# The ninth block's squared rows transposed by DMA in place of TensorE

## The chip, the cores and the metric

One Trainium2 chip, all 8 of its cores, each with its own share of the batch and no traffic between them. The metric is the device time of one launch in microseconds, taken on the slowest core.

## The reference, cut to what matters

One layer of a hybrid decoder: a combined input projection, sliding-window attention and a causal convolution side by side, an output projection, and then the MLP in which the change lies, followed by a last RMSNorm.

```python
def sq_relu_mlp(h, g, w_up, w_down):
    a = jax.nn.relu(jnp.einsum('btd,df->btf', rms_norm(h, g), w_up))
    return jnp.einsum('btf,fd->btd', a * a, w_down)
```

The model width is 2048, the hidden width of the MLP 8192. A core has 1152 rows of h in nine blocks of 128: eight of a prompt and the ninth of sampled tokens.

## The kernel before, in words

The MLP runs in NCH = 8 slices (s_) of 1024 hidden columns. A slice has two up tiles (ft = 0, 1) of 512 columns and two down tiles. Weights lie in two buffers W0 and W1 of 2 MB in bf16; POOL asks for the tiles in order (pool_load_w, L1588), each as soon as the last product that reads its buffer is done. The first up tile of a slice is asked for in the middle of the downs of the slice before, the second up tile when these downs are done, the first down tile when the pairs of the first up tile are done, the second down tile behind the pairs of the second.

The normed rows, transposed, lie in xT2, A11 to A22 are quarters of it for the first eight blocks. For an up tile TensorE first computes the ninth block (pe_up9, L688): 16 matmuls with the block's rows stationary, so that the result stands in PSUM with rows on the partitions. Then come two pairs (pe_pair, L715), which compute the first eight blocks by a scheme of Strassen's kind with seven products of eight matmuls each, with the weights stationary, so that these results stand with hidden columns on the partitions, as the downs need them in AM. VectorE prepares differences of weight quarters (TB0 to TB3, dve_T, L1410) for the next pair inside the present one (dve_pair, L1442), and adds and squares the products' sums; ScalarE copies sums out of PSUM (act_pair, L971).

The ninth block alone has to be turned. ScalarE takes its relu into r9 (L969), VectorE squares that into o9 (dve_sq9, L1428), TensorE transposes o9 in four steps of 128 columns into PSUM bank 7 (pe_tr9, L700), behind the second product of the first pair, and ScalarE copies the bank into AM (L988). This is done for 15 up tiles: all but the first of slice 0, which is computed another way. The downs of the slice (pe_down, L753) read AM, the ninth block first.

In dve_pair of the second pair of the first up tile (ft = 0, j = 1) the first instruction is dve_T for the next up tile, which waits for the load of that tile (wwait); behind it on VectorE stand the additions of the same pair, and TensorE's last product of that pair waits for the one into Q5 (s_t22).

SP's queue carries the small transfers and, within the MLP, three copies from one HBM tensor to another: of ck_raw (nks), cv_raw (nvs) and st_raw (ncs). Each stands behind a wait for a weight tile (L1715 to L1720), and what is issued on SP is issued in the order written.

Of the kernel before, what the change touches and what calls it, by code (L numbers as in the profile page):

```python
# [8 lines left out]
AF = mybir.ActivationFunctionType  # L9
# [11 lines left out]
def build_nc():  # L21
# [36 lines left out]
    with es:  # L58
# [4 lines left out]
        def alloc(name, shape, dtype, at=None):  # L63
            n = 1
            for s_ in shape[1:]:
                n *= s_
            nbytes = n * mybir.dt.size(dtype)
            off = cur[0] if at is None else at
            assert off % 32 == 0
            assert off + nbytes <= top, (name, off, nbytes, top)  # L70
            t = nc.alloc_sbuf_tensor_at(name, list(shape), dtype, offset=off)
            offs[name] = off
            if at is None:
                cur[0] = off + _a32(nbytes)
            return t

        def sem(name):
            return es.enter_context(nc.semaphore(name))
# [23 lines left out]
        ident = alloc("ident", [128, 128], BF16)  # L102
# [39 lines left out]
        AM = alloc("AM", [128, 8, 1152], BF16, at=offs["ATc"])  # L142
# [7 lines left out]
        o9 = alloc("o9", [128, 512], BF16, at=offs["masks"] + 4096)  # L150
# [13 lines left out]
        def pbf(i):  # L164
            return PB[i][:].bitcast(BF16)[:, 0:512].rearrange("p (j t) -> p j t", j=4)
# [97 lines left out]
        s_dm = sem("s_dm")  # L263
# [14 lines left out]
        s_xm = sem("s_xm")  # L278
        s_xr = sem("s_xr")
        s_xq = sem("s_xq")  # L280
        s_xt = sem("s_xt")
        s_xe = sem("s_xe")
        s_dh = sem("s_dh")
        d_y = sem("d_y")

# [2 lines left out]
        NCH = 8  # L288
# [22 lines left out]
        def downs(s_):  # L311
            return DOWN if s_ < NCH - 1 else LAST
# [13 lines left out]
        def pair(s_, ft, j):  # L326
            return 4 * s_ + 2 * ft + j - 2


        def xtile(s_, ft):  # L330
            return 2 * s_ + ft - 1
# [87 lines left out]
        def evd_after(n):  # L419
            return 2 * (n + 1) if n < 10 else 20 + n - 9  # L420
# [4 lines left out]
        def wwait(e, t):  # L425
            e.wait_ge(d_w[t % 2], wcount[t])
# [270 lines left out]
                               start=(kc == 0), stop=(kc == 15))  # L697
            ins.then_inc(s_xm, 1)

        def pe_tr9(e, s_, ft):  # L700
            e.wait_ge(s_xq, xtile(s_, ft) + 1)
            if xtile(s_, ft) >= 1:
                e.wait_ge(s_xe, xtile(s_, ft))
            if s_ >= 1:
                e.wait_ge(s_dh, 36 * s_ - 2)
            for c in range(4):
                ins = e.transpose(pbf(7)[:, c, :], o9[:, c * 128:(c + 1) * 128], ident[:])
            ins.then_inc(s_xt, 1)

        def pe_product(e, bank, wt, act, first, last):  # L710
            for kc in range(8):
                ins = e.matmul(PB[bank][:], wt[:, kc, :], act[:, kc, :], start=(first and kc == 0), stop=(kc == 7), skip_group_check=True)  # L712
            ins.then_inc(s_pp, 1)

        def pe_pair(e, s_, ft, j):  # L715

            g, k = pair(s_, ft, j), (T_MLP + ft) % 2
            a, c, b = ABANK[g % 2], CBANK[g % 2], BBANK[g % 2]
            if g >= 2:
                e.wait_ge(s_r21, g - 1)  # L720
            else:
                e.wait_ge(s_ur, 12)
                e.wait_ge(s_evd, evd_after(18))
                e.wait_ge(s_eva, eva_after(18))
            pe_product(e, a, quad(k, 0, 0, j), A11, True, False)
            e.wait_ge(s_T[0], g + 1)
            e.wait_ge(s_S[0], 2)
            if g >= 2:
                e.wait_ge(s_t12, g - 1)
            pe_product(e, c, TB[0], SA[0], True, False)  # L730
            if j == 0:
                pe_tr9(e, s_, ft)
            e.wait_ge(s_T[1], g + 1)
            e.wait_ge(s_S[1], 2)
            e.wait_ge(s_r1, g + 1)
            pe_product(e, a, TB[1], SA[1], False, False)
            e.wait_ge(s_S[2], 2)
            e.wait_ge(s_q5, g + 1)
            pe_product(e, c, quad(k, 1, 1, j), SA[2], False, True)
            e.wait_ge(s_T[2], g + 1)  # L740
            e.wait_ge(s_S[3], 2)
            e.wait_ge(s_r2, g + 1)
            pe_product(e, a, TB[2], A21, False, False)
            if g >= 2:
                e.wait_ge(s_t11, g - 1)
            if s_ >= 1:
                e.wait_ge(s_dh, 36 * s_)
            pe_product(e, b, quad(k, 1, 0, j), A12, True, True)
            e.wait_ge(s_T[3], g + 1)
            e.wait_ge(s_t22, g + 1)  # L750
            pe_product(e, a, TB[3], A22, False, True)

        def pe_down(e, s_, i):  # L753
            dg, b = downs(s_)[i]
            n = 36 * s_ + i
            tile = dtile(s_, i)
            last = pair(s_, 1, 1) + 1
            wwait(e, tile)
            if i == 0:
                e.wait_ge(s_xe, xtile(s_, 1) + 1)  # L760
                if s_ == 0:
                    e.wait_ge(s_ua, 12)
            elif i == 2:
                e.wait_ge(s_c11, last)
                e.wait_ge(s_c12, last)
            elif i == 10:
                e.wait_ge(s_c22, last)
                e.wait_ge(s_c21, last)
            if i >= 4:
                e.wait_ge(s_dh, n - 3)  # L770
            elif i == 0:
                e.wait_ge(s_xr, xtile(s_, 1) + 1)
            elif i >= 2:
                e.wait_ge(s_t11, last)
            Wt = W[tile % 2][:].rearrange("p (c u) n -> p c (u n)", u=2)
            for c in range(8):
                ins = e.matmul(PB[DB[i % 4]][:], AM[:, c, (b - 1) * 128:b * 128],  # L777
                               Wt[:, c, (dg % 2) * 512:(dg % 2) * 512 + 512], start=(c == 0), stop=(c == 7))
            ins.then_inc(s_dm, 1)
# [191 lines left out]
        def act_pair(e, s_, ft, j):  # L971
            g = pair(s_, ft, j)
            a, c = PB[ABANK[g % 2]], PB[CBANK[g % 2]]
            e.wait_ge(s_pp, 7 * g + 1)
            if g >= 1:
                e.wait_ge(s_c11, g)
            e.activation(out=U1[:], in_=a[:], func=AF.Copy).then_inc(s_r1, 1)
            e.wait_ge(s_pp, 7 * g + 2)
            if g >= 1:
                e.wait_ge(s_c22, g)  # L980
            else:
                e.wait_ge(s_ua, 12)
            e.activation(out=Q5[:], in_=c[:], func=AF.Copy).then_inc(s_q5, 1)
            if j == 0:
                e.wait_ge(s_xt, xtile(s_, ft) + 1)
                if s_ > 0:
                    e.wait_ge(s_dm, 36 * s_)
                e.activation(out=AM[:, 4 * ft:4 * ft + 4, 1024:1152], in_=pbf(7), func=AF.Copy).then_inc(s_xe, 1)  # L988
            e.wait_ge(s_pp, 7 * g + 3)
            if g >= 1:  # L990
                e.wait_ge(s_c12, g)
            e.activation(out=U2[:], in_=a[:], func=AF.Copy).then_inc(s_r2, 1)
            e.wait_ge(s_pp, 7 * g + 7)
            if g >= 1:
                e.wait_ge(s_c21, g)
            e.activation(out=R21[:], in_=a[:], func=AF.Relu).then_inc(s_r21, 1)  # L996
# [431 lines left out]
        def dve_sq9(e, s_, ft):  # L1428
            u = xtile(s_, ft)
            e.wait_ge(s_xr, u + 1)  # L1430
            if u >= 1:
                e.wait_ge(s_xt, u)
            e.tensor_tensor(out=o9[:], in0=r9[:], in1=r9[:], op=ALU.mult).then_inc(s_xq, 1)

        def dve_relu2(e, s_, src, fb, half_, ready, done, g):
# [221 lines left out]
        def sp_shift(e, c, quarters=(0, 1, 2, 3)):  # L1657
# [3 lines left out]
            for q in quarters:  # L1661
                for a_ in range(4):
                    e.dma_start(out=MT[32 * a_:32 * a_ + 32, q, :],  # L1663
                                in_=UT[c % 2][32 * q:32 * q + 32, 2 + a_:1666 + a_]).then_inc(d_m, 16)

        def sp_h(e, dg, b0, b1, sem_):
            e.dma_start(out=h[:, dg, b0 - 1:b1 - 1, :], in_=xin[b0 * 128:b1 * 128, dg * 512:(dg + 1) * 512].rearrange(
                "(b p) n -> p b n", p=128)).then_inc(sem_, 16)

        def sp_program(e):  # L1670
# [41 lines left out]
            sp_h(e, 3, 1, 10, d_h[3])  # L1712
            e.wait_ge(s_lm, 6)
            e.dma_start(out=gbc[:], in_=gains_d[1].partition_broadcast(128)).then_inc(d_gbc, 16)
            wwait(e, T_MLP + 2)  # L1715
            e.dma_start(out=nks_o[:, 0:120, :], in_=ck_raw[:, 8:128, :]).then_inc(d_raw, 16)
            wwait(e, T_MLP + 4)
            e.dma_start(out=nvs_o[:, 0:120, :], in_=cv_raw[:, 8:128, :]).then_inc(d_raw, 16)
            wwait(e, T_MLP + 6)
            e.dma_start(out=ncs_o[:, 0:22, :], in_=st_raw[:, 8:30, :]).then_inc(d_raw, 16)  # L1720
            e.wait_ge(s_pp, 7 * 30)
            e.dma_start(out=gbc[:], in_=gains_d[2].partition_broadcast(128)).then_inc(d_gbc, 16)
            for k in range(8):
# [4 lines left out]
                            in_=hb(b)).then_inc(d_y, 16)  # L1728
# [144 lines left out]
```

## Time and profile before

| | |
|---|---|
| median of 3 runs | 1484.56 us (1482.52 to 1487.12) |
| profiled execution | 1482.5 us |
| its span, slowest core (core 7) | 1481.0 us |
| spans of the cores | 1472.8 to 1481.0 us |
| busy: PE, DVE, ACT, POOL | 97%, 53%, 23%, 6% |
| matmuls of the downs (L777) | 520.8 us of PE's busy time |

The span is the time from the first to the last instruction of a core. Busy time is a mean over stages: the MLP takes the stretch from about 520 us to the end. Queue q0 has POOL's loads, which cast on the way, q1 what SP and ScalarE issue.

### The profile page before, as it was taken

Reading aid. Unit: us, or ns where it says so; the run is one execution under the profiler, and the core shown is the slowest. Engines: PE = TensorE matmul, PEld = TensorE weight load, DVE = VectorE, ACT = ScalarE, POOL = GpSimd, SP = SyncE. Lnnn points to the kernel's source line nnn. Section 1 sums busy time; section 2 is a strip of 40 time slices with the busy share of each in tenths; the row PEclk is TensorE's granted clock in tenths of the full one; section 3 lists DMA queues with packets and bytes.
Section 4 is the critical chain, followed back from the end, with each engine's and each line's share of the span. In section 5 each row is a group of like instructions: output and inputs, shape, how many; then the busy total and the mean of one; then the engine's idle time right before and its main releaser. Section 6 shows DMA issues by size and latency. Waiting matters only on the chain.

```text
span 1481.0 us, 24482 instructions; the slowest of 8 cores (1472.8 to 1481.0 us)
## 1 busy us (share of the span) xinstructions
PE 1431.1 (97%) x8280; PEld 691.0 (47%) x8280; DVE 781.2 (53%) x1442; ACT 336.6 (23%) x730; POOL 81.5 (6%) x85
## 2 busy tenths in 40 slices
PE   5999999999899999999999999999999999999997
PEld 3544545555344454444444444444444444444443
DVE  4722677777285765445445445445435435534556
ACT  4722322322354531011002002002101101100245
POOL 0010000000000000000000000000000000000042
PEclk9999999999999999999999999999999999999999
DMA  9985572835953336564354346334533543345346
GB/s 281 202 129 71 95 109 59 147 73 105 295 152 58 58 58 126 84 126 97 65 90 74 58 62 110 58 57 76 95 58 57 91 80 58 57 82 89 58 101 240
DMA packets 95912, 149.59 MB, mean 101 GB/s; under 512 B 4273, under 2 KB 59313, under 8 KB 93393
## 3 DMA queue, kind: packets, MB, share of 16 engines
q0 software_dynamic: 76048, 91.85, 39.4%
q1 hardware_dynamic: 19090, 54.80, 12.1%
q8 instruction: 73, 1.20, 0.3%
q10 hardware_dynamic: 656, 1.38, 0.3%
q14 instruction: 45, 0.37, 0.1%
HBM read 215.61 MB, written 15.99 MB: 156 GB/s over the span
## 4 chain that ended last, share of the span: by engine, by line
PE 90%; DMA 3%; DVE 3%; issue 2%; ACT 1%; SPq 1%; DVEq 0%; ACTq 0%
PE pb L777 25%; PE pb L712 19%; PE sc L777 8%; PE pb L670 8%; PE pb L456 6%; PE sc L712 5%; PE pb L499 4%; PE pb L511 4%; PE pb L696 3%; PE pb L684 2%; DMA xs<-xin 1%; DMA h<-xin 1%; PE pb L537 1%; SPq L1663 1%; PE sc L439 1%
## 5 line engine op out<-in xcount | busy, mean ns | idle before, releaser
L777 PE MATMUL pb<-W,AM 128*128 128x512 bf16 x1728 | 384.7, 379 | 0.0
L777 PEld LDWEIGHTS pb<-W,AM 128*128 128x128 bf16 x1728 | 169.1, 98 | 203.9
L1477 DVE TENSOR_TENSOR h<-h,pb 128x512 f32<-128x512 f32 x216 | 148.5, 687 | 201.2 <-PE pb L777 201.1
L777 PE MATMUL sc<-W,AM 128*128 128x512 bf16 x576 | 136.1, 379 | 0.0
L969 ACT ACTIVATE r<-pb 128x512 f32<-128x512 f32 x15 | 9.0, 597 | 478.0 <-PE pb L696 478.0
L712 PE MATMUL pb<-xT,TB 128*128 128x512 bf16 x480 | 113.4, 379 | 0.0
L456 PE MATMUL pb<-W,xT 128*128 128x512 bf16 x416 | 94.0, 379 | 1.3 <-ACT xT L868 1.0
L777 PEld LDWEIGHTS sc<-W,AM 128*128 128x128 bf16 x576 | 56.4, 98 | 68.0
L1477 DVE TENSOR_TENSOR h<-h,sc 128x512 f32<-128x512 f32 x72 | 49.5, 688 | 67.5 <-PE sc L777 67.5
L712 PE MATMUL pb<-xT,W 128*128 128x512 bf16 x360 | 85.0, 379 | 0.0
L712 PE MATMUL pb<-SA,TB 128*128 128x512 bf16 x360 | 85.0, 379 | 0.0
L1385 DVE TENSOR_TENSOR h<-h,pb 128x512 f32<-128x512 f32 x72 | 49.0, 685 | 51.1 <-PE pb L670 40.2
L712 PEld LDWEIGHTS pb<-xT,TB 128*128 128x128 bf16 x480 | 47.0, 98 | 56.6
L499 PE MATMUL pb<-xT,W 128*128 128x384 bf16 (+1 forms) x384 | 71.9, 343 | 0.9 <-ACT QT L899 0.9
L670 PE MATMUL pb<-W,QT 128*128 128x512 bf16 x288 | 66.1, 389 | 5.5 <-DVE h L1385 5.4
L924 ACT ACTIVATE Pb<-sc,negm 128x128 bf16<-128x128 f32 (+1 forms) x144 | 42.9, 380 | 114.6 <-DVE negm L1279 108.8
L511 PE MATMUL pb<-xT,W 128*128 128x384 bf16 (+1 forms) x384 | 68.2, 331 | 0.0
L670 PE MATMUL pb<-W,ATc 128*128 128x512 bf16 x288 | 63.3, 379 | 0.2
L1425 DVE TENSOR_TENSOR TB<-W 128x1024 bf16<-128x1024 bf16 x60 | 41.2, 687 | 39.2 <-PE pb L712 29.3
L996 ACT ACTIVATE R<-pb 128x512 f32<-128x512 f32 x30 | 17.9, 597 | 189.0 <-PE pb L712 189.0
L456 PEld LDWEIGHTS pb<-W,xT 128*128 128x128 bf16 x416 | 39.5, 98 | 44.6 <-issue 1.9
L857 ACT ACTIVATE sqscr<-h 128x512 bf16<-128x512 f32 x72 | 45.3, 630 | 49.6 <-DVE h L1477 28.1
(190 smaller groups left out, 1628.3 us busy)
## 6 DMA issues: line engine op xcount, KB each, us to landing
W<-w_up POOLq DMA_DIRECT2D x16, 2048.0 KB, 15.4
W<-w_down POOLq DMA_DIRECT2D x16, 2048.0 KB, 14.7
MT<-UT SPq DMA_DIRECT2D x120, 104.0 KB, 2.4
xs<-xin SPq DMA_DIRECT2D x10, 1024.0 KB, 11.6
W<-w_in POOLq DMA_DIRECT2D x8, 1024.0 KB, 15.6
W<-w_out POOLq DMA_DIRECT2D x4, 2048.0 KB, 16.8
y<-h SPq DMA_DIRECT2D x8, 1024.0 KB, 4.7
h<-xin SPq DMA_DIRECT2D x3, 2304.0 KB, 13.9
```

What stands on the lines that cost most here:

```text
L456: ins = e.matmul(PB[k][:], xT[:, kc, b * 128:(b + 1) * 128], Wt[:, kc, :], start=(kc == 0), stop=(kc == 15))
L499: ins = e.matmul(PB[(2 * i) % 3][:, 0:t1_ - t0], Wt[:, kc, o:o + 128], xT[:, kc, t0:t1_], start=(kc == 0), stop=(kc == 15))
L511: ins = e.matmul(PB[(2 * i + 1) % 3][:, 0:t1_ - t0], Wt[:, kc, o:o + 128], xT[:, kc, t0:t1_], start=(kc == 0), stop=(kc == 15))
L670: ins = e.matmul(PB[OB[i]][:], lhs, Wt[:, c, (dg % 2) * 512:(dg % 2) * 512 + 512], start=(c == 0), stop=(c == 7))
L696: ins = e.matmul(PB[6][:], xT2[:, kc, 1024:1152], W[(T_MLP + ft) % 2][:, kc, :], start=(kc == 0), stop=(kc == 15))
L712: ins = e.matmul(PB[bank][:], wt[:, kc, :], act[:, kc, :], start=(first and kc == 0), stop=(kc == 7), skip_group_check=True)
L777: ins = e.matmul(PB[DB[i % 4]][:], AM[:, c, (b - 1) * 128:b * 128], Wt[:, c, (dg % 2) * 512:(dg % 2) * 512 + 512], start=(c == 0), stop=(c ...
L857: e.activation(out=scr, in_=h[:, dg, blk - 1, :], func=AF.Square, scale=float(1.0 / np.sqrt(D)), accum_out=sqp[:, 9 * (n // 36) + blk - 1, ...
L924: ins = e.activation(out=Pb[k][:, i, 0:nk], in_=S4[:, i, 0:nk], func=AF.Exp, scale=0.125, bias=negm[k][:, i:i + 1])
L1385: e.tensor_tensor(out=hv, in0=hv, in1=PB[OB[i]][:], op=ALU.add).then_inc(s_oh, 1)
L1425: e.tensor_tensor(out=TB[which][:], in0=in0[:, :, :], in1=in1[:, :, :], op=ALU.subtract).then_inc(s_T[which], 1)
L1477: e.tensor_tensor(out=hv, in0=hv, in1=PB[DB[i % 4]][:], op=ALU.add).then_inc(s_dh, 1)
```

## The change

For each of the fifteen up tiles the four transposes on TensorE and ScalarE's copy are taken out. SP issues one transposing DMA from o9 into the ninth block's columns of AM instead, with a semaphore of its own (d_t9). The first down of a slice waits for the transfer of the second up tile, and VectorE's next square into o9 for the transfer before. The fifteen transfers are written into SP's program around the three copies.

```diff
-        def pe_tr9(e, s_, ft):
-            e.wait_ge(s_xq, xtile(s_, ft) + 1)
-            if xtile(s_, ft) >= 1:
-                e.wait_ge(s_xe, xtile(s_, ft))
-            if s_ >= 1:
-                e.wait_ge(s_dh, 36 * s_ - 2)
-            for c in range(4):
-                ins = e.transpose(pbf(7)[:, c, :], o9[:, c * 128:(c + 1) * 128], ident[:])
-            ins.then_inc(s_xt, 1)
...
             pe_product(e, c, TB[0], SA[0], True, False)
-            if j == 0:
-                pe_tr9(e, s_, ft)
...
             if i == 0:
-                e.wait_ge(s_xe, xtile(s_, 1) + 1)
+                e.wait_ge(d_t9, 16 * (xtile(s_, 1) + 1))
...
             e.activation(out=Q5[:], in_=c[:], func=AF.Copy).then_inc(s_q5, 1)
-            if j == 0:
-                e.wait_ge(s_xt, xtile(s_, ft) + 1)
-                if s_ > 0:
-                    e.wait_ge(s_dm, 36 * s_)
-                e.activation(out=AM[:, 4 * ft:4 * ft + 4, 1024:1152], in_=pbf(7), func=AF.Copy).then_inc(s_xe, 1)
...
             if u >= 1:
-                e.wait_ge(s_xt, u)
+                e.wait_ge(d_t9, 16 * u)
             e.tensor_tensor(out=o9[:], in0=r9[:], in1=r9[:], op=ALU.mult).then_inc(s_xq, 1)
...
+        def sp_tr9(e, s_, ft):
+            e.wait_ge(s_xq, xtile(s_, ft) + 1)
+            if s_ > 0:
+                e.wait_ge(s_dm, 36 * s_)
+            e.dma_start_transpose(out=AM[:, 4 * ft:4 * ft + 4, 1024:1152], in_=o9[:]).then_inc(d_t9, 16)
...
             e.dma_start(out=gbc[:], in_=gains_d[1].partition_broadcast(128)).then_inc(d_gbc, 16)
+            sp_tr9(e, 0, 1)
             wwait(e, T_MLP + 2)
             e.dma_start(out=nks_o[:, 0:120, :], in_=ck_raw[:, 8:128, :]).then_inc(d_raw, 16)
+            sp_tr9(e, 1, 0)
             wwait(e, T_MLP + 4)
             e.dma_start(out=nvs_o[:, 0:120, :], in_=cv_raw[:, 8:128, :]).then_inc(d_raw, 16)
+            sp_tr9(e, 1, 1)
             wwait(e, T_MLP + 6)
             e.dma_start(out=ncs_o[:, 0:22, :], in_=st_raw[:, 8:30, :]).then_inc(d_raw, 16)
+            for s_ in range(2, NCH):
+                for ft in range(2):
+                    sp_tr9(e, s_, ft)
             e.wait_ge(s_pp, 7 * 30)
```

On TensorE, at the start of the first pair of slice 0, second up tile (xT quarters of the activations, SA sums of them, TB differences of weights, o the squared rows), before:

```order
1129 L712 MATMUL pb<-SA_128,TB_131 128x512 [waits s_T0,s_S0]
1130 L712 MATMUL pb<-SA_128,TB_131 128x512 x7
1131 L707 MATMUL pb<-ident,o_139 128x128 [waits s_xq]
1132 L707 MATMUL pb<-ident,o_139 128x128 x3
1133 L712 MATMUL pb<-SA_129,TB_132 128x512 [waits s_T1,s_S1,s_r1]
```

and after:

```order
1129 L701 MATMUL pb<-SA_128,TB_131 128x512 [waits s_T0,s_S0]
1130 L701 MATMUL pb<-SA_128,TB_131 128x512 x7
1131 L701 MATMUL pb<-SA_129,TB_132 128x512 [waits s_T1,s_S1,s_r1]
1132 L701 MATMUL pb<-SA_129,TB_132 128x512 x7
1133 L701 MATMUL pb<-SA_130,W_59 128x512 [waits s_S2,s_q5]
```

The transposes and their wait for s_xq are gone, and the third product follows the second.

On SP, from the load of the gains to the end of the MLP, before:

```order
78 L1714 DMA gbc<-gains 128x2048 [waits s_lm]
79 L1716 DMA nks<-ck_raw 16x2x15360 [waits d_w1]
80 L1718 DMA nvs<-cv_raw 16x2x15360 [waits d_w1]
81 L1720 DMA ncs<-st_raw 16x2x11264 [waits d_w1]
82 L1722 DMA gbc<-gains 128x2048 [waits s_pp]
```

and after:

```order
78 L1702 DMA gbc<-gains 128x2048 [waits s_lm]
79 L1652 DMA_TRANSPOSE AM<-o_139 128x4x128 [waits s_xq]
80 L1705 DMA nks<-ck_raw 16x2x15360 [waits d_w1]
81 L1652 DMA_TRANSPOSE AM<-o_139 128x4x128 [waits s_xq,s_dm]
82 L1708 DMA nvs<-cv_raw 16x2x15360 [waits d_w1]
83 L1652 DMA_TRANSPOSE AM<-o_139 128x4x128 [waits s_xq,s_dm]
84 L1711 DMA ncs<-st_raw 16x2x11264 [waits d_w1]
85 L1652 DMA_TRANSPOSE AM<-o_139 128x4x128 [waits s_xq,s_dm] x12
```

Each of the three copies now stands behind a transfer that waits for o9 of its up tile.

## Rows read from the trace of the kernel before

**Rows 1.** The page, part 1: busy time of each engine, share of the span, instructions.
```profile
PE 1431.1 (97%) x8280; PEld 691.0 (47%) x8280; DVE 781.2 (53%) x1442; ACT 336.6 (23%) x730; POOL 81.5 (6%) x85
```
**Rows 2.** Timeline, TensorE, core 7, slice 7, second up tile (start us, length us, engine, line).
```profile
1389.54 0.39 PE L707 MATMUL pb<-ident,o 128*128 128x128 bf16 x4
1389.77 1.89 PE L712 MATMUL pb<-SA,TB 128*128 128x512 bf16 x8
1391.49 1.89 PE L712 MATMUL pb<-SA,W 128*128 128x512 bf16 x8
...
1401.85 1.89 PE L712 MATMUL pb<-SA,TB 128*128 128x512 bf16 x8
1403.58 1.89 PE L712 MATMUL sc<-SA,W 128*128 128x512 bf16 x8
```
**Rows 3.** The transposes by line (duration ns min/median/max, first and last start).
```profile
L707 PE MATMUL pb<-ident,o x60: 219/219/219, 564.5 to 1389.7; 128*128 128x128 bf16 x60
```
**Rows 4.** Waits, VectorE, core 3, 580 to 1400 us (us, times, longest).
```profile
DVE TB L1425 <- DMA W<-w_up: 15.9, 7, 2.8
```
**Rows 5.** Landing of w_up loads: core 3 all, then slice 1's second, cores 3, 7.
```profile
DMA to landing us min/median/max: 18.8/19.4/23.7
...
core 3 of [0, 1, 2, 3, 4, 5, 6, 7], span 1479.5 us
...
DMA to landing us min/median/max: 19.6/19.6/19.6
...
core 7 of [0, 1, 2, 3, 4, 5, 6, 7], span 1481.0 us
...
DMA to landing us min/median/max: 16.7/16.7/16.7
```
**Rows 6.** Copies MT<-UT inside SBUF, core 7: landing of all 120; queue, 168 to 182 us.
```profile
DMA to landing us min/median/max: 2.2/2.4/15.1
...
q1 hardware_dynamic: 768, 1.70, 50.4%
```
**Rows 7.** Timeline, core 7, slice 7: the square into o9 and the first down.
```profile
1387.17 0.69 DVE L1433 TENSOR_TENSOR o<-r 128x512 bf16<-128x512 f32 x1 [2.23 <-ACT r L969]
...
1410.48 1.89 PE L777 MATMUL pb<-W,AM 128*128 128x512 bf16 x8
```
**Rows 8.** Timelines of POOL, VectorE and TensorE, core 3, slice 1, first up tile.
```profile
646.79 1.14 POOL L1606 DMA_DIRECT2D W<-w_up  x1 [29.70 <-PE sc L777]
...
650.60 0.69 DVE L1433 TENSOR_TENSOR o<-r 128x512 bf16<-128x512 f32 x1 [2.98 <-ACT r L969]
...
666.51 0.69 DVE L1425 TENSOR_TENSOR TB<-W 128x1024 bf16<-128x1024 bf16 x1 [2.37 <-DMA W<-w_up]
...
669.08 0.69 DVE L1453 TENSOR_TENSOR U<-U,sc 128x512 f32<-128x512 f32 x1 [1.01 <-PE sc L712]
...
670.80 0.69 DVE L1457 TENSOR_TENSOR Q<-Q,pb 128x512 f32<-128x512 f32 x1 [0.17 <-PE pb L712]
...
672.19 1.89 PE L712 MATMUL pb<-xT,TB 128*128 128x512 bf16 x8
```
**Rows 9.** Timelines, core 7: the copy of cv_raw, and POOL's load of slice 1's second tile.
```profile
636.63 0.59 SPq L1718 DMA_DIRECT2D nvs<-cv_raw  x1
...
648.35 1.14 POOL L1606 DMA_DIRECT2D W<-w_up  x1 [29.70 <-PE sc L777]
```
**Rows 10.** DMA queues (packets, MB, share) and the copy's landing: core 3, then core 7.
```profile
q1 hardware_dynamic: 48, 1.97, 64.0%
...
nvs<-cv_raw SPq DMA_DIRECT2D x1, 1920.0 KB, 10.6
...
q1 hardware_dynamic: 48, 1.97, 54.4%
```
**Rows 11.** Landing of w_out loads, core 7: issued at 326.4, and at 363.4 beside h.
```profile
DMA to landing us min/median/max: 15.9/15.9/15.9
...
DMA to landing us min/median/max: 24.6/24.6/24.6
```

More of the change, by code:

```diff
@@ L280, in build_nc @@
         s_xq = sem("s_xq")
-        s_xt = sem("s_xt")
-        s_xe = sem("s_xe")
+        d_t9 = sem("d_t9")
         s_dh = sem("s_dh")
```

## The prediction

> **What bounds the kernel now.** I read the page first [rows 1]: TensorE is busy for 97% of the span, and the other engines far less. So only what shortens or stretches TensorE's own chain can move the end. The timeline of TensorE inside the last slice of the MLP [rows 2] shows how tight that chain is: products of eight matmuls start every 1.72 us (1389.77 to 1391.49), and between two of them stand the four transposes of the ninth block, from 1389.54 to 1389.77. They take 0.23 us of the engine's pace, though each is recorded with 219 ns [rows 3], because matmuls are pipelined. No product in that stretch starts late.
>
> What else can end last there? On core 7, the slowest, nothing: no wait of TensorE is listed in the MLP. Core 3 is the one to look at. There VectorE waits for the `w_up` load in 7 places, 15.9 us in all [rows 4], one in each slice from s_ = 1 on. The load of the second up tile is asked for when the downs of the slice before are done, and takes 19.6 us on core 3 and 16.7 on core 7; the spans of both cores stand there too [rows 5]. It already comes after the moment when VectorE wants it; only slack behind it keeps TensorE from feeling it. Any DMA work that the change puts beside this load is therefore the thing to price.
>
> **The change, step by step.**
> 1. Off TensorE: 15 groups of four transposes, 15 x 0.23 = 3.4 us, all on the path. The product behind them waits for TB1, SA1 and U1; in the pair without transposes that product follows at the same pace (1401.85 to 1403.58), so nothing takes over the gap. Term: -3.4.
> 2. Off ScalarE: 15 copies. ScalarE is 23% busy and no one waits for it there; 0.
> 3. Onto SP and its queue: 15 transfers, 128 KB each. No row shows such a transfer. Its latency: the nearest row is the copy inside SBUF of 104 KB from the same queue, 2.2 us alone and 15.1 beside loads [rows 6]. o9 is written by 1387.86 and the first down, which now waits for the transfer, starts at 1410.48 [rows 7]: 22.6 us of cover, a little less for the waits themselves. The next user of o9 comes a whole up tile later, which is longer still. Ends 2.2 and 15.1, both below 22.6; 0. Its work on the DMA engines: sixteen such copies took 50.4% of 14 us [rows 6], that is 0.44 us each, or x = 0.5 us for 128 KB; from below 0, from above what rival B says. I take 0.5, since it is the same path and nearly the same size.
> 4. Deadline of the second up load. On core 3 in slice 1 it is issued at 646.79 and VectorE starts the first difference (TB0 of the next tile) at 666.51; the add of U2 then still waits 1.01 us for TensorE, and the add into Q5, on which the pair's last product waits, starts at 670.80, ends at 671.49, and TensorE starts that product at 672.19 [rows 8]. Pushed together (second difference 0.87 after the first, then 0.61, 0.87, 0.61 to the start of the Q5 add, its 0.69, 0.2 to TensorE's weight load at 671.98) the first difference may start at 668.1, 21.3 us after the issue; less the 0.23 us by which TensorE is now ahead, and 0.1 from landing to start, the load must land within 21.0 us. Core 3 has 21.0 - 19.6 = 1.4 us left, core 7 4.3; by the waits on this load, which core 3 alone has in every slice, the others lie above core 3.
> 5. The transfer of the first up tile (ft = 0) runs inside that load. With x = 0.5 core 3's load lands at 20.1, still in time: 0 in the slices where nothing else is there. The one of the second up tile runs inside the first down load, which is asked for before that tile's pairs and used only behind them; 0.
> 6. What the new waits hold up on SP. sp_tr9(1, 0) stands ahead of the copy of cv_raw, and the queue is in order. Before, that copy went out at 636.63 on core 7 [rows 9], when the first up load had landed and 12 us before the second was issued at 648.35, so it met no load. Now SP waits for o9 of slice 1, which on core 3 is computed from 650.60 [rows 8], so the copy leaves at about 651.5, in the middle of the second up load. The copies of ck_raw and st_raw keep their times: the transfers ahead of them are issued before the loads that they wait for have landed. What the displaced copy does to the load, n, no row shows. It is 1920 KB; its packets kept the 16 DMA engines busy for 64.0% of 11 us on core 3, n = 7.0, and 54.4%, 6.0, on core 7; it took 10.6 us to land [rows 10]. From below 0 (they overlap without cost), from above 10.6 (one after the other). For a collision there is a row: the `w_out` load took 15.9 us alone and 24.6 beside the transfers of h [rows 11], 8.7 more. I take the engine time, 7.0 on core 3, which lies between.
>    Core 3: the load lands after 19.6 + 0.5 + 7.0 = 27.1 us, 6.1 past the deadline, once. Core 7: 16.7 + 0.5 + 6.0 - 21.0 = 2.2.
>
> **The sum**, by core, from the spans: core 3: 1479.5 - 3.4 + 6.1 = 1482.2; core 7: 1481.0 - 3.4 + 2.2 = 1479.8. Core 3 becomes the slowest; the end moves from 1481.0 to 1482.2, +1.2 us. The profiled execution took 1482.5 with a span of 1481.0, and so would take 1483.7; against the median of the runs, 1484.56, the same +1.2 gives **1485.8 us**. About 0.3% (4.5 us) is what a measurement of this kernel can tell from no change, so this is no change.
>
> Two figures of the Trainium skill stand beside this. "TensorE: Matmul & The Clock Gate", Part 4: PE-mode transpose, gives about 275 ns for one transpose in a kernel's context; by it the 60 would be worth an estimated 16.5 us and the time 1469; the trace disagrees, with 0.23 us for four [rows 2]. "VectorE: DVE Perf Modes", The three transpose paths, speaks against the change: 1309 ns for 128x128 by DMA against 390 on TensorE. Four of them would be an estimated 5.2 us; as latency that is covered by 22.6 us and the sum stays, as work of the DMA engines it is rival B with x = 5.2 and 1512.
>
> **The rivals.**
> A. *The displaced copy costs the load little.* With n below 2.4 core 3 ends at 1475.2 + n (1479.5 - 3.4 - 0.9 + n), under core 7's 1477.6, and the whole -3.4 shows: 1481.2. For it: what the engines' busy time of the copy is worth when its packets alternate with others, no row shows, and core 7 has 4.3 us of slack. Against: the load beside h landed 8.7 us later. Chance 0.28.
> B. *The transpose is heavy work for the DMA engines, and delays the second up load in every slice* (slower). Place: core 3, slices 1 to 7. From x = 1.6 on the six other loads, which take 19.4 at the median [rows 5], land past 21.0. Core 3 then ends at 1472.1 + 7x, or 1475.7 + 7x against the median: x = 3 gives 1496.7, and from x = 1.9 it is slower by over 0.3%. For it: core 3's load is late already [rows 4], and a transpose scatters each row over the partitions, which the plain copy doesn't [rows 6]. Against: 128 KB is 3% of the 4 MB that the load reads. Chance 0.19.
> C. *The transfer lands after more than 22.6 us*, and the first down waits, 8 times: landing at 25 us gives 8 x 2.4 = 19 us more than A, 1500. The plain copies took 15.1 at most [rows 6]. Chance 0.03.
> D. *The transposes cost TensorE their recorded time*, 60 x 219 ns = 13.1 us: 1471.5. The pace speaks against it [rows 2]. Chance 0.02.
> E. *The gap stays*, since the next product waits for something else: with the collision 1489.2. The pace in pairs without transposes excludes nearly all of it. Chance 0.03.
> My forecast has 0.45.
>
> **How the numbers follow.** The range is 1480 to 1491: A with its spread at the bottom, the forecast with n up to 10.6 (1489.4), and B up to x = 2.2 at the top; about 0.2 is left outside, most of it B. Faster by over 0.3% (below 1480.1) is D, the lower edge of A and a little of the forecast's: 0.12. Slower by over 0.3% (above 1489.0) is nearly all of B, C, half of E and the forecast's upper edge: 0.23. The rest, 0.65, is within 0.3%.
>
> **What would show it.** Right: no row of the transpose on TensorE; products in the pairs at 1.72 us throughout but for one wait of a last product in slice 1 for VectorE's Q5 add, about 6 us on core 3 and 2 on core 7; cv_raw issued near 652; the second up load of slice 1 landing at 23 to 27 us and the others within 1 us of before; transposes landing in 2 to 15 us. A: that wait absent or under 1 us and all spans down by 3.4. B: such a wait in each slice on core 3, and up loads longer by x. C: TensorE's first down waiting for the AM transfer. The prediction is wrong as a whole if the end moves for a reason outside slice 1 and these loads.

## The result and the profile after

The changed kernel takes 1490.32 us (median of 6 runs, 1489.8 to 1493.98), the kernel before beside it 1483.79 (6 runs, 1482.52 to 1487.12): the ratio is 1.0047, with an interval of 1.0033 to 1.0061. It is 6.5 us slower, and the interval lies clear of 1; the forecast was 1.2 us slower than before, 1485.8 against a median of 1484.56, and called no change. In some executions of the experiments further down, the cores of one die run at a lower clock and the time is several per cent longer; the ratios and their intervals leave these out, the medians beside them don't.

The page of after, part 1 (busy us and share of the span, instructions), and the head of part 4 (the chain that ended last, by engine):

```profile
PE 1425.5 (96%) x8108; PEld 688.3 (46%) x8220; DVE 781.0 (52%) x1442; ACT 329.1 (22%) x715; POOL 81.6 (5%) x85
...
PE 87%; DMA 5%; DVE 3%; issue 2%; SPq 1%; ACT 1%; DVEq 0%; ACTq 0%; POOLq 0%
```

Beside [rows 1] the 60 transposes and the 15 copies are gone (TensorE's weight loads 8280 to 8220, ScalarE 730 to 715; PE's own count is lower still, since some matmul records are missing from this trace), and the span has still grown. So the next view is TensorE's waits. They are listed here for cores 2, 7 and 3 of after, from 480 us to the end (engine, line, what was waited for, us, times, longest):

```profile
core 2 of [0, 1, 2, 3, 4, 5, 6, 7], span 1488.2 us
...
PE pb L701 <- DVE Q L1439: 7.8, 1, 7.8
...
core 7 of [0, 1, 2, 3, 4, 5, 6, 7], span 1488.1 us
...
PE pb L701 <- DVE Q L1439: 9.5, 1, 9.5
...
core 3 of [0, 1, 2, 3, 4, 5, 6, 7], span 1472.7 us
...
PE pb L701 <- DVE Q L1439: 1.6, 1, 1.6
```

The wait of step 6 is there, one time on each core, at the place foretold: TensorE's last product of the pair waits for VectorE's add into Q5. (The only other wait in this stretch is 1.1 us for xT, ahead of the slices, and before has it too.) The other five cores have 6.6, 7.2, 3.8, 6.8 and 7.4 us. Now follow it back on core 2, in the timelines of SP, POOL, VectorE and TensorE in slice 1 (start us, length us, in brackets the idle time before and its releaser):

```profile
653.08 1.92 SPq L1652 DMA_TRANSPOSE AM<-o  x1
655.10 2.29 SPq L1708 DMA_DIRECT2D nvs<-cv_raw  x1
...
648.44 1.14 POOL L1588 DMA_DIRECT2D W<-w_up  x1 [29.70 <-PE sc L764]
...
677.80 0.69 DVE L1407 TENSOR_TENSOR TB<-W 128x1024 bf16<-128x1024 bf16 x1 [12.24 <-DMA W<-w_up]
...
680.74 0.68 DVE L1439 TENSOR_TENSOR Q<-Q,pb 128x512 f32<-128x512 f32 x1
...
681.57 3.57 PE L701 MATMUL pb<-xT,TB 128*128 128x512 bf16 x8 [7.79 <-DVE Q L1439]
684.93 4.36 PE L695 MATMUL pb<-W,xT 128*128 128x512 bf16 x15
689.13 1.89 PE L701 MATMUL pb<-xT,W 128*128 128x512 bf16 x8
```

The copy of cv_raw leaves at 655.10, behind the transposing transfer on SP's queue, 6.66 us into the up load that POOL asked for at 648.44; before it left at 636.63 on core 7 [rows 9]. VectorE waits 12.24 us for that load with its first difference, and the add into Q5 stands behind it. What the DMA view of core 2 of after says of the same stretch, 646 to 686 us (queue lines: packets, MB, share of 16 engines; issue lines: KB, us to landing):

```profile
q0 software_dynamic: 2064, 2.10, 48.0%
q1 hardware_dynamic: 592, 2.10, 22.0%
...
W<-w_up POOLq DMA_DIRECT2D x1, 2048.0 KB, 29.2
...
nvs<-cv_raw SPq DMA_DIRECT2D x1, 1920.0 KB, 19.1
AM<-o SPq DMA_TRANSPOSE x1, 15.6
```

The load takes 29.2 us and the copy 19.1, where before the copy alone landed in 10.6 on core 3 [rows 10] and in 8.4 to 12.2 over the eight cores. Are the other up loads longer too? The landings of all 16 up loads and 2 of `w_in` (min, median, max), on cores 2, 7 and 3 of after:

```profile
DMA to landing us min/median/max: 13.9/15.0/29.2
...
DMA to landing us min/median/max: 18.0/19.1/31.0
...
DMA to landing us min/median/max: 13.7/14.5/23.1
```

Only the one load stands out. On cores 0 to 7 it landed after 28.0, 28.6, 29.2, 23.0, 25.2, 28.3, 28.8 and 31.0 us; each core's median of up loads was 14.5 to 18.6, so this load is 8.5 to 14.3 us longer, 12.0 in the mean. The core with slow loads is now core 7; before it was core 3, whose `w_up` loads took 18.8 to 20.0 us then (the 23.7 in [rows 5] is a load of `w_in`) and have a median of 14.5 here. Which core has them changes from run to run.

The wait doesn't account for all. In the timeline above, the product at 681.57 and the 16 matmuls at 684.93 take 7.56 us up to 689.13. The same 24 matmuls on core 3 of after take 673.56 - 668.38 = 5.18:

```profile
668.38 1.89 PE L701 MATMUL pb<-xT,TB 128*128 128x512 bf16 x8 [1.57 <-DVE Q L1439]
...
673.56 1.89 PE L701 MATMUL pb<-xT,W 128*128 128x512 bf16 x8
```

The windows of core 2 of after say why (window, its length, busy us and instructions of PE, PEld, DVE, ACT, POOL, then the granted TensorE clock, DMA share, GB/s):

```profile
675.00:678.00 3.00, 0.00 (x0) 0.00 (x0) 0.20 (x1) 0.00 (x0) 0.00 (x0) 0.70 0.29 40
...
682.00:684.00 2.00, 2.00 (x6) 0.68 (x5) 1.83 (x4) 0.00 (x0) 0.00 (x0) 0.50 0.06 12
684.00:686.00 2.00, 2.00 (x6) 0.73 (x5) 0.36 (x2) 0.60 (x1) 0.32 (x1) 0.50 0.00 0
...
688.00:690.00 2.00, 2.00 (x11) 0.89 (x10) 0.00 (x0) 0.26 (x1) 0.00 (x0) 1.00 1.03 177
```

While TensorE waited its granted clock fell to 0.50, which is the level of 1.2 GHz; it came back to work at that level, with 6 matmuls in 2 us where there are 11 later, and had 2.4 GHz again by 688. That is 7.56 - 5.18 = 2.4 us on core 2. On core 3, which waited 1.6 us, the clock stayed at 1.00.

The account can be closed on one core. The rows of the ninth block's up matmuls span the MLP from its second up tile to its last one. Core 7 before, then core 7 after (line, count, duration ns min/median/max, first and last start):

```profile
L696 PE MATMUL pb<-W,xT x240: 379/379/379, 557.6 to 1385.9; 128*128 128x512 bf16 x120
```
```profile
L695 PE MATMUL pb<-W,xT x240: 379/379/380, 556.8 to 1393.2; 128*128 128x512 bf16 x120
```

828.3 us became 836.4, 8.1 more. That is -3.2 for the 14 groups of transposes inside the stretch (14 x 0.23), +9.5 for the wait and, as what is left, +1.8 for the clock (6.77 us instead of 5.18 for the 24 matmuls give 1.6 of it). Core 3 went from 828.2 to 826.8: -3.2 + 1.6 is -1.6, measured -1.4. Such differences on the other cores are +2.3 to +7.2. The end is set by cores 2 and 7, 1488.2 and 1488.1, against 1481.0. The spans also carry what lies ahead of the stretch, which shifts from run to run without the change: core 2 entered it at 558.1 where before it was 554.7, and this is 3.4 of the 10.3 us by which its span grew; core 3 entered it 5.1 us earlier.

### The profile page after: what moved, and what is told of

It is laid out like the page before. It is cut to its first block, busy times and chain, and to the rows that moved or that the text cites. A ratio compares the mean times of both kernels' runs of the same rounds, so it can differ in the third digit from the quotient of the medians.

```text
span 1488.2 us, 24207 instructions; the slowest of 8 cores (1472.7 to 1488.2 us)
## 1 busy us (share of the span) xinstructions
PE 1425.5 (96%) x8108; PEld 688.3 (46%) x8220; DVE 781.0 (52%) x1442; ACT 329.1 (22%) x715; POOL 81.6 (5%) x85
## 4 chain that ended last, share of the span: by engine, by line
PE 87%; DMA 5%; DVE 3%; issue 2%; SPq 1%; ACT 1%; DVEq 0%; ACTq 0%; POOLq 0%
PE pb L764 25%; PE pb L701 18%; PE sc L764 8%; PE pb L669 7%; PE pb L455 6%; PE sc L701 5%; PE pb L498 4%; PE pb L510 4%; PE pb L695 3%; DMA W<-w_up 2%; PE pb L683 2%; DMA h<-xin 1%; DMA xs<-xin 1%; SPq L1645 1%; PE pb L536 1%
## 6 DMA issues: line engine op xcount, KB each, us to landing
W<-w_down POOLq DMA_DIRECT2D x16, 2048.0 KB, 13.9
W<-w_in POOLq DMA_DIRECT2D x8, 1024.0 KB, 16.7
h<-xin SPq DMA_DIRECT2D x3, 2304.0 KB, 16.5
```

## The experiments

The theory at the start: the delay comes from the copy of cv_raw meeting the load, since SP issues it behind the transposing transfer. Its rival: the transposing transfers themselves are what burdens the DMA engines. Ratios are to the kernel before, timed on the same chip in the same rounds.

**1. e1_copy_ahead.** The copy stands ahead of the transfer again.

```diff
-            sp_tr9(e, 1, 0)
             wwait(e, T_MLP + 4)
             e.dma_start(out=nvs_o[:, 0:120, :], in_=cv_raw[:, 8:128, :]).then_inc(d_raw, 16)
+            sp_tr9(e, 1, 0)
```

> The kernel after, with the copy of cv_raw written ahead of the transpose of slice 1's first up tile on SP. Theory (the loss is the displaced copy alone): the copy goes out near 636 again and meets no load, TensorE has no wait in the MLP, the DMA transposes still land in 8 to 15 us, and the 3.4 us of the removed transposes show: 1480.4 us if the kernel before takes 1483.8 (ratio 0.9977). Rival (the fifteen transposing transfers themselves lengthen the loads or cost something else): still slower than before, 1485 us or more.

Measured: 1483.32 us (12 runs) beside 1485.72, ratio 0.9978 (0.9961 to 0.9995). The copy is issued at 636.14 and lands in 9.2 us. Core 7 of this kernel, the same row as above:

```profile
L695 PE MATMUL pb<-W,xT x240: 379/379/379, 557.2 to 1382.4; 128*128 128x512 bf16 x120
```

825.2 us against 828.3: -3.1, step 1 by itself, and the six other cores without a wait have between 824.9 and 825.2. One core had a wait all the same, core 1 (its waits, then the landings of its up and `w_in` loads):

```profile
PE pb L701 <- DVE Q L1439: 4.6, 1, 4.6
```
```profile
DMA to landing us min/median/max: 13.6/19.0/26.0
```

There one up load took 26.0 us with no copy beside it. The ratio is the 0.9977 that was expected, with one wait more than the none that was expected. So the order on SP's queue is the whole loss, and not the transfers; but the deadline of step 4 is near enough that a load passes it by chance on some core.

**2. e2_before_copy_late.** The kernel before, with only the copy made late; the transposes stay on TensorE.

```diff
             wwait(e, T_MLP + 4)
+            e.wait_ge(s_xq, 2)
             e.dma_start(out=nvs_o[:, 0:120, :], in_=cv_raw[:, 8:128, :]).then_inc(d_raw, 16)
```

> The kernel before, its transposes on TensorE and ScalarE's copy kept; only the copy of cv_raw also waits for slice 1's first o9 (s_xq >= 2), so it goes out near 653. Theory (the copy beside the second up load makes that load land after 25 us or more): TensorE waits once, 5 to 9 us, for VectorE's add into Q5, then runs at the lower clock for a few us; 1483.8 + 6 to 10 = 1490 to 1494 us. Rival (the collision needs the transposing transfer ahead of the copy): the load lands by 21 us, no wait, 1484 us.

Measured: 1495.07 us (4 runs), ratio 1.0060 (1.0043 to 1.0078). The wait is back on every core, 1.2 to 8.2 us, and the load lands after 22.8 to 29.9 us, 12.6 over the core's median in the mean. On core 7 the wait, and the landing in the DMA view from 640 to 690 us:

```profile
PE pb L712 <- DVE Q L1457: 6.1, 1, 6.1
```
```profile
W<-w_up POOLq DMA_DIRECT2D x1, 2048.0 KB, 27.8
```

The late copy alone makes the loss, without any transposing transfer; the rival has no part in it. The time is 9.4 us above that of before, within the 6 to 10 expected; the waits spread wider than the expected 5 to 9.

**3. e3_no_transpose.** What do the fifteen transfers cost? e1 with fourteen of them left out.

```diff
-                e.wait_ge(d_t9, 16 * (xtile(s_, 1) + 1))
+                e.wait_ge(d_t9, 16)
...
-                e.wait_ge(d_t9, 16 * u)
+                e.wait_ge(d_t9, 16)
...
-            sp_tr9(e, 1, 0)
...
-            sp_tr9(e, 1, 1)
...
-            for s_ in range(2, NCH):
-                for ft in range(2):
-                    sp_tr9(e, s_, ft)
```

> As e1, but 14 of the 15 transposing transfers are left out (only the first is kept), so the ninth block's columns of AM keep the values of slice 0 in the later slices. Theory: the transfers cost nothing where they are covered, so this is the same as e1 within 1 us, 1480.4 us, and up loads land up to 1 us earlier than in e1 (x, the work of one transfer on the DMA engines). Rival (they cost): this is faster than e1 by 2 us or more.

Measured: 1483.34 us (11 runs), ratio 0.9985 (0.9971 to 1.0000), the interval overlapping that of e1. The stretch is 824.9 to 825.9 us on all cores, with 825.9 where a load that landed after 22.0 us made TensorE wait 0.6. The transfers cost TensorE nothing.

**4. e4_small_packets.** Why does a copy that takes 7 us of the engines lengthen the load by 12? One thought was its size of pieces: 48 packets carry 1.97 MB [rows 10], and the load's small packets could queue behind each. Here it is written in pieces of four rows, 4 KB each, in place of 60 KB.

```diff
-            e.dma_start(out=nvs_o[:, 0:120, :], in_=cv_raw[:, 8:128, :]).then_inc(d_raw, 16)
+            e.dma_start(out=nvs_o[:, 0:120, :].rearrange("s (g w) c -> g s (w c)", w=4), in_=cv_raw[:, 8:128, :].rearrange(
+                "s (g w) c -> g s (w c)", w=4)).then_inc(d_raw, 16)
```

> The kernel after, order on SP unchanged, with the displaced copy of cv_raw written in pieces of 4 KB in place of 60 KB. It tells why the load was longer by 8 to 14 us beside a copy whose own engine time is 6 to 7 us. Theory P (large packets hold each DMA ring and block the load's small ones): with small pieces the load lands at 22 us or earlier, the wait is under 2 us, 1482 us. Theory M (copy and load share what memory gives, whatever the pieces): the load still lands at 25 us or more, and the time stays at 1490 us.

Measured: 1490.93 us (10 runs), ratio 1.0028 (1.0014 to 1.0042). The DMA view of core 2, 646 to 686 us:

```profile
q1 hardware_dynamic: 1039, 2.10, 22.9%
...
W<-w_up POOLq DMA_DIRECT2D x1, 2048.0 KB, 28.9
nvs<-cv_raw SPq DMA_DIRECT2D x1, 1920.0 KB, 21.1
```

1039 packets instead of 592 (544 of either are the transposing transfer's, so the copy has 495 instead of 48) move the same 2.10 MB, and the load gains nothing: it lands after 23.9 to 30.4 us, 12.3 over the median in the mean. The ratio is lower than that of after (1.0047), but the intervals overlap. The size of pieces is not the cause.

**5. e6_half_copy.** The copy moves 60 of 120 rows.

```diff
-            e.dma_start(out=nvs_o[:, 0:120, :], in_=cv_raw[:, 8:128, :]).then_inc(d_raw, 16)
+            e.dma_start(out=nvs_o[:, 0:60, :], in_=cv_raw[:, 8:68, :]).then_inc(d_raw, 16)
```

> The kernel after, with the displaced copy of cv_raw cut to its first 60 rows of each sequence (983 KB in place of 1966 KB; half of the sampled values is left out). If the load is lengthened in proportion to the bytes of the copy (about 13 us for all of it), it lands some 6 to 7 us later than in the other slices, at 21 to 25 us, TensorE waits 0 to 4 us, and the time is 1481 to 1486 us with the kernel before at 1484 to 1486. Rival (the collision has a fixed price, whatever the size): landings stay at 25 to 30 us and the time near 1490.

Measured: 1484.1 us (10 runs), ratio 0.9989 (0.9975 to 1.0004). The load lands after 18.9 to 28.8 us, 7.2 over the median in the mean, and the waits are 0 to 7.3. Half of the bytes, about 0.6 of the delay: it grows with the amount. The time is as expected; landings and waits beyond the expected 25 and 4 us came on cores 4 and 5, whose loads were slow in every slice (medians of 20 us), and by a little on core 7.

**6. e7_write_only.** As many bytes into the same output, but out of SBUF, so that HBM is written and not read.

```diff
-            e.dma_start(out=nvs_o[:, 0:120, :], in_=cv_raw[:, 8:128, :]).then_inc(d_raw, 16)
+            e.wait_ge(d_kvo, 34 * 16)
+            e.dma_start(out=nvs_o.rearrange("s (q w) c -> (s q) (w c)", q=8)[:, 0:3840],
+                        in_=xT2[:].rearrange("p a b -> p (a b)").bitcast(F32)[:, 0:3840]).then_inc(d_raw, 16)
```

> The kernel after, with the displaced copy replaced by a transfer of as many bytes (1966 KB) out of SBUF (the normed rows xT2) into the same output; the sampled values are left out. It writes memory but doesn't read it. Theory M (copy and load share the memory): half of the memory traffic, so the load is longer by about half as much, 5 to 8 us, and TensorE waits under 3 us; 1482 to 1486 us. Theory Q (they share the 16 DMA engines, which move the same bytes): the load is still longer by 10 us or more and the time stays near 1490.

There is no ratio; the profiled execution took 1488.84 us. The load lands after 21.0 to 26.2 us, 8.0 over the median in the mean, with waits of 0 to 4.8. Core 2, the same view:

```profile
W<-w_up POOLq DMA_DIRECT2D x1, 2048.0 KB, 25.1
...
nvs<-xT SPq DMA_DIRECT2D x1, 1920.0 KB, 17.8
```

With the same bytes through the DMA engines, but half of the traffic of HBM, the delay falls by a third, to near what half a copy gives. Were the bytes through the engines all that counts, it would have stayed at 12. The 8.0 is the upper end of theory M's 5 to 8 and under theory Q's 10; the time and the longest wait are above what M gave, 1486 and 3 us. The result speaks for memory traffic as a part; it doesn't prove it, since the packets' form differs too (144 packets in place of 48), and what such a transfer takes of the engines by itself wasn't measured.

**7. e8_late_difference.** A remedy for the near deadline: e1, and in the second pair the differences for the next up tile stand behind the additions.

```diff
-            if more:
+            if more and j == 0:
                 dve_T(e, 0, *nxt)
                 dve_T(e, 1, *nxt)
...
             dve_relu2(e, s_, U1, f1, 0, s_t11, s_c11, g)
+            if more and j == 1:
+                dve_T(e, 0, *nxt)
+                dve_T(e, 1, *nxt)
```

> As e1 (copy of cv_raw ahead), and VectorE's first two weight differences for the second up tile, which wait for its load, stand behind the three additions of the pair in place of ahead of them. The load may then land 27 us after its issue in place of 21. Theory: the single waits of 0.6 to 4.6 us on one core that e1 and e3 showed when a load was late by chance are gone; the time is 1480.4 to 1482 us where the kernel before takes 1484 to 1485.7, ratio 0.9965 to 0.998. Rival (the differences are now late for TensorE's next pair): slower than e1, by 1 us or more in each slice.

Measured: 1482.89 us (12 runs) beside 1486.05, ratio 0.9968 (0.9951 to 0.9985), the lowest of all with an interval, though the interval overlaps that of e1 (0.9961 to 0.9995). No core waits in the MLP. VectorE and then TensorE on core 7, slice 1:

```profile
675.75 0.69 DVE L1421 SCALAR_TENSOR_TENSOR AM<-U 128x512 bf16<-128x512 f32 x1 [0.17 <-DVE U L1443]
676.36 0.68 DVE L1407 TENSOR_TENSOR TB<-W 128x1024 bf16<-128x1024 bf16 x1
```
```profile
674.55 1.89 PE L701 MATMUL pb<-xT,TB 128*128 128x512 bf16 x8
676.28 3.62 PE L695 MATMUL pb<-W,xT 128*128 128x512 bf16 x16
```

The first difference now starts behind the additions, at 676.36, and TensorE goes from the last product into the next up tile at 676.28 without a gap.

**8. e9_after_late_difference.** The same move in the changed kernel, with the copy still late.

```diff
-            if more:
+            if more and j == 0:
...
+            if more and j == 1:
+                dve_T(e, 0, *nxt)
+                dve_T(e, 1, *nxt)
```

> The kernel after, order on SP unchanged (the copy still beside the load), with the two differences moved as in e8. Theory (the price was the place of VectorE's wait): TensorE waits for the load itself or for VectorE only where it lands after 27 us, 0 to 4 us on the slowest core in place of 7 to 9.5; 1482 to 1486 us. Rival (the time went into something other than this wait): stays at 1490.

Measured: 1487.11 us (10 runs), ratio 1.0010 (0.9998 to 1.0021). The load lands as late as in after (24.0 to 31.6 us). The wait for Q5 is gone, and TensorE waits for the load itself, 0 to 4.9 us. The timeline of TensorE on core 7:

```profile
679.46 4.95 PE L695 MATMUL pb<-W,xT 128*128 128x512 bf16 x16 [4.86 <-DMA W<-w_up]
684.24 1.89 PE L701 MATMUL pb<-xT,W 128*128 128x512 bf16 x8
```

Between the ratios of after (1.0047) and e1 (0.9978) it gives back about half. The time and the longest wait are 1 us above what was expected. The wait had come through VectorE's order, but behind it stands a second limit: the next up tile's own matmuls need the load too. These 16 take 4.78 us instead of 3.45 (673.56 - 670.11 on core 3 of after), the clock again: it was granted at 0.50 from 680 to 682.

**9. e10_quiet_transfer.** e8, and the transfer of the second up tile issued only when the first down load has landed.

```diff
             if s_ > 0:
                 e.wait_ge(s_dm, 36 * s_)
+            if ft == 1:
+                wwait(e, T_MLP + 4 * s_ + 2)
             e.dma_start_transpose(out=AM[:, 4 * ft:4 * ft + 4, 1024:1152], in_=o9[:]).then_inc(d_t9, 16)
```

> As e8, but the transposing transfer of a slice's second up tile is issued only when the slice's first down load has landed, so that it runs beside no load; that of the first up tile stays beside a load. It tells what of the 8 to 15 us to landing is the transfer's own. Theory: the quiet ones land in 2 to 5 us, the others in 8 to 15 as before, TensorE's first downs don't wait, and the time is as e8's (1481 to 1483 us). Rival (a transposing transfer takes 8 us by itself): the quiet ones take as long, and first downs wait where the load landed late.

Measured: 1480.23 us, one run, beside 1483.96, one run. No core waits in the MLP. The DMA view of core 2, 809 to 814 us, shows a transposing transfer by itself:

```profile
q1 hardware_dynamic: 544, 0.13, 13.6%
...
AM<-o SPq DMA_TRANSPOSE x1, 2.4
```

It lands in 2.4 us, and 13.6% of 5 us is 0.7 us of the engines' work.

## Where the prediction was right and where it was wrong

**The mechanism of step 6 was right; its term n was too small.** I took the copy's engine time, 7.0 and 6.0 us, with bounds of 0 and 10.6. The load became 8.5 to 14.3 us longer, 12.0 in the mean and beyond the upper bound on six of the eight cores: there load and copy together take longer than one after the other. So the end moved by 6.5 us and not by 1.2, and what was called no change is a loss clear of the interval. The bound was set by the thought that the worst is a queue. e2 shows that it is the copy and nothing else, e4 that the size of its pieces is not the cause, e6 that it grows with the bytes.

The queues' shares say where the excess lies. For an up load without the copy beside it, core 2 of after, 766 to 790 us:

```profile
q0 software_dynamic: 2036, 2.07, 54.3%
```

That is 13.0 us of the 16 engines' time; beside the copy the load's packets took 48.0% of 40 us, 19.2. Over the eight cores they took 16.6 us in the mean where the same core's second up loads in slices 2 to 4 took 13.7, and the copy's packets, with 1.2 us taken off for the transposing transfer on the same queue, took 9.0 where by themselves in before they took 6.8. 16.6 - 13.7 + 9.0 is 11.9, nearly all of the 12.0. Engine time was the right measure, then, but it was taken from a copy that ran alone, and both transfers' packets take longer when they run together.

Why they do is open. e7 points to the traffic of HBM, to which all eight cores add the same copy at nearly the same time, and the traces point the same way: in each of after, e2, e4 and e9 the two cores that issued the load first were lengthened least, by 8.5 to 10.4 us where the others were by 10.7 to 15.4; in e6 and e7 this isn't as clear. On the first of all in after, core 3, load and copy took 13.9 and 7.1 us of engine time, hardly more than alone. A run with the copy late on one core alone would tell, and wasn't made.

**A term was missing: the clock.** By the same account as for core 7, seven cores lost another 1.6 to 2.6 us behind the wait, and core 3 at most 0.2. The prediction took a wait to cost its own length and nothing for the clock.

**Step 4, the deadline, held.** It said that the load must land within 21.0 us. Landing less wait is 21.4 to 21.5 on all eight cores.

**Which core, missed.** I carried the landing times of each core over. Core 3's slow loads were gone, and core 7, put at 16.7 + 0.5 + 6.0 = 23.2 us, landed at 31.0. It waited 9.5 us instead of 2.2, lost 1.8 by the clock, and had started the stretch 0.8 earlier: 7.3 + 1.8 - 0.8 is 8.3, which is the way from the 1479.8 of the sum to the 1488.1 of the profile. That the measured time still lies in the range is in part luck. By the sum's own way, with 12.0 for n and 1.8 for the clock, core 3 would have ended at an estimated 1479.5 - 3.4 + 11.1 + 1.8 = 1489.0, which against the median is 1492.6 and above the range; but its slow loads were gone, and it ended first of all.

**Step 1, right.** -3.4 in all; -3.1 to -3.2 measured for 14 of the 15 groups in e1, e3 and e8. **Step 2, right:** TensorE had no wait for ScalarE in the MLP.

**Step 3, right in effect.** The transfers of after, core 2 (issue duration ns on SP's queue; landing), and the DMA queue around one that runs beside an up load, 766 to 790 us:

```profile
L1652 SPq DMA_TRANSPOSE AM<-o x15: 1189/1220/1921, 563.5 to 1395.5; - x15
...
DMA to landing us min/median/max: 8.6/9.5/15.6
```
```profile
q1 hardware_dynamic: 544, 0.13, 4.4%
```

Landings were 8.2 to 15.6 us over all cores, inside the 2.2 to 15.1 that I gave but for half a microsecond, and under the 22.6 of cover. The engines' work was 4.4% of 24 us, 1.1 us, and 0.7 in quiet, not 0.5. The landings agree: in slices 2 to 7 each core's median second up load, which has a transfer beside it, took 0.6 to 1.2 us longer than its median first one, where before the difference was -0.4 to 0.4. "VectorE: DVE Perf Modes" of the Trainium skill, The three transpose paths, gives 1309 ns for 128x128 by DMA, four of which would be an estimated 5.2 us; here four come in one transfer of 2.4 us in quiet, and the load beside it set the rest.

**Step 5, right:** no wait of TensorE in slices 2 to 7 of after, though core 7 had late up loads and VectorE waited for them 6 times, slice 1 among them.

**The rivals.** A needed n below 2.4; even half a copy had 7.2 in the mean and 4.2 at least. B needed x of 1.6 and more and a wait in each slice on the slow core; x was about 1, and core 7 had one wait, in slice 1 alone. C: no down waited for a transfer. D and E: in e1 the stretch shrank by the pace of the gap, neither by the 13.1 us recorded nor by nothing. The measured time lies inside the range, at its upper edge, near where the forecast with n at 10.6 stood; it is slower by over 0.3%, to which the prediction gave 0.23. One figure beside the sum is off: 16.5 us less than 1484.56 is 1468.1, not 1469.

## What to carry to other kernels

When a step is put on a queue in order, look first at what stands behind it there: here the new transfer itself was free and the copy that it pushed 17 us back (core 7: 636.63 to 653.91) cost more than was won. Give a collision of two large transfers an upper bound beyond their sum, and add to a wait of TensorE's own length what its clock takes afterwards. If a remedy is wanted, move the displaced transfer ahead again (0.22% faster than before) and the work that waits for a load behind the work that doesn't (0.32%; the intervals of the two overlap).

## What was not expected of the hardware

- A 1.97 MB copy from HBM to HBM beside a 4 MB casting load made the load 12.0 us longer, on all eight cores at once; alone the copy landed in 8.4 to 12.2. With 495 packets instead of 48 it was 12.3. The packets of both took longer of the engines than alone, 16.6 us for 13.7 and 9.0 for 6.8.
- A transposing transfer of 128x512 in bf16 took 2.4 us in quiet and 8.2 to 15.6 beside loads, with 1.2 us to issue on SP.
- After waits of 3.8 us and more TensorE resumed at 1.2 GHz and paid 1.6 to 2.6 us; after one of 1.6 us it kept 2.4 GHz.
